# Differential self-attention with its combination two steps behind the scores

**Profiler page.** How to read it: one execution, slowest core, us unless ns; L and a number is a source line. 1 busy time by engine, 2 the same in 40 slices (tenths; PEclk the granted TensorE clock), 3 DMA queues, 4 the chain that set the end, 5 groups by cost and what they waited for, 6 DMA issues and landing times. The chain is left out here.

```text
span 1467.6 us, 19675 instructions
## 1 busy us (share of the span) xinstructions
PE 1433.6 (98%) x7272; PEld 1190.8 (81%) x7280; DVE 951.9 (65%) x1559; ACT 664.2 (45%) x1298; POOL 90.7 (6%) x132
## 2 busy tenths in 40 slices
PE   9999999999989999999999989999999999999998
PEld 7889888885669988888887878888888788888886
DVE  4883565628878524543553798887776576467898
ACT  6324222327776424433432665444455464444443
POOL 1000000000002001010000360000000000000011
PEclk9999999999999999999999999999999999999999
DMA  9212111102003611311231333664343797766463
GB/s 318 60 30 58 29 30 29 57 2 87 1 1 124 243 58 73 107 59 43 72 109 50 134 117 115 215 200 172 145 158 120 236 348 265 261 222 193 156 229 129
DMA packets 94606, 185.52 MB, mean 126 GB/s; under 512 B 10160, under 2 KB 28592, under 8 KB 92464
## 3 DMA queue, kind: packets, MB, share of 16 engines
q1 hardware_dynamic: 87312, 153.30, 31.0%
q10 hardware_dynamic: 7200, 30.97, 6.2%
HBM read 142.30 MB, written 41.94 MB: 126 GB/s over the span
## 5 line engine op out<-in xcount | busy, mean ns | idle before, releaser
L2179 PE MATMUL ps<-wh,oph 128*128 128x512 f32 (+1 forms) x576 | 216.0, 375 | 0.0
L2181 PE MATMUL ps<-wh,opl 128*128 128x512 f32 (+1 forms) x576 | 212.1, 368 | 0.0
L2180 PE MATMUL ps<-wl,oph 128*128 128x512 f32 (+1 forms) x576 | 211.9, 368 | 0.0
L2179 PE MATMUL ps<-d_ring 128*128 128x512 f32 x448 | 174.6, 390 | 2.1 <-DVE d_ring L2053 2.1
L2181 PE MATMUL ps<-d_ring 128*128 128x512 f32 x448 | 174.5, 390 | 0.0
L2180 PE MATMUL ps<-d_ring 128*128 128x512 f32 x448 | 174.3, 389 | 0.0
L775 POOL TENSOR_TENSOR rms<-stat,mhalf 128x1 f32<-128x1 f32 (+2 forms) x59 | 54.4, 924 | 1326.9 <-DVE stat L1388 1305.2
L2181 PEld LDWEIGHTS ps<-wh,opl 128*128 128x128 f32 x576 | 108.3, 188 | 19.2
L2180 PEld LDWEIGHTS ps<-wl,oph 128*128 128x128 f32 x576 | 108.4, 188 | 17.7
L2179 PEld LDWEIGHTS ps<-wh,oph 128*128 128x128 f32 x576 | 108.3, 188 | 17.7 <-ACT vt L968 0.2
L1306 ACT ACTIVATE d_ring<-left_raw 128x512 fp32r<-128x512 f32 x112 | 70.4, 629 | 96.6 <-PE ps L2181 74.2
(11 more groups left out here) (362 smaller groups left out, 2928.8 us busy)
## 6 DMA issues: line engine op xcount, KB each, us to landing
right_raw<-in_w_down_dram SPq DMA_DIRECT2D x128, 256.0 KB, 3.9
u_kept_s<-us SPq DMA_DIRECT2D x64, 256.0 KB, 2.2
left_raw<-u_kept_s SPq DMA_DIRECT2D x64, 256.0 KB, 2.8
w_blk<-in_w_up_blocks_dram ACTq DMA_DIRECT2D x14, 1024.0 KB, 5.6
left_raw<-u_kept_a SPq DMA_DIRECT2D x48, 256.0 KB, 3.0
raw<-in_w_in_dram SPq DMA_DIRECT2D x16, 512.0 KB, 3.9
u_kept_a<-u SPq DMA_DIRECT2D x24, 256.0 KB, 2.3
x_in<-in_x_dram SPq DMA_DIRECT2D x8, 512.0 KB, 9.2
```

Source lines behind the costliest of these rows:

```text
L2179: te.matmul(o, lh, rh, start=first, stop=False)
L2180: te.matmul(o, lh, rl, start=False, stop=False)
L2181: return te.matmul(o, ll, rh, start=False, stop=last)
```

**Timings so far.**

| what | value |
|---|---|
| time, median of 3 | 1467.37 us |
| profiled execution, span | 1467.6 us |
| TensorE busy, whole span | 1433.6 us, 98% |
| VectorE, ScalarE busy, whole span | 951.9 us (65%), 664.2 us (45%) |
| 340 to 430 us (90 us of self-attention): TensorE, VectorE, ScalarE busy | 83.85, 74.42, 65.95 us |
| maximum (L1657), 64 times in 334 to 446 us | 46.8 us, mean 752 ns |
| exponential (L1008), 64 times | 47.3 us, 368 to 1117 ns; its read of the sum, mean 205 ns |
| combination (L1667), 32 times | 26.2 us, 350 to 1285 ns |
| reciprocal (L1664) and ratio (L1665) ahead of it | mean 161 and 220 ns |
| copy of transposed probabilities (L1025), 48 times | 23.6 us, mean 491 ns |
| square of a memory tile (L848), 2 times | mean 1046 ns |
| ScalarE waiting for a maximum (L1657) | 20.6 us, 18 times |
| VectorE waiting for an exponential (L1008) | 15.0 us, 17 times |

**Computes.**

```python
# q, k: 4 heads x 2 components x 64; v: 4 heads x 128; 1024 tokens in 8 query blocks of 128
s = einsum('bhcqd,bhckd->bhcqk', qb, k) * scale      # c = 0, 1: the two components
s = where(causal, s, -inf)
p = softmax(s, axis=-1)
attn = p[:, :, 0] - lam * p[:, :, 1]                 # the combination
o = einsum('bhqk,bhkv->bhqv', attn, v)
...
mem_h = rms_norm(mem, norm_mem_kv)                   # 256 memory tokens, for cross-attention
```

**Change tried.** The combination of step n-2, instead of n-1, runs in iteration n, and the transposes, their copies and the products with the values each move one iteration later (n-3 and n-4). The probabilities get a third buffer. The pipeline has one iteration more. The memory tokens' squares move from iterations 6 and 7 to 24 and 25, their means to 25 and 26, and their normalisation to 27 and 28.

```diff
+MEM_AT = (24, 25)
-        probs = at("probs", "OPH", 0, [P, 2, 2, T])
-        probs_t = at("probs_t", "OPH", 16384, [P, 2, NT, P])
+        probs = at("probs", "OPH", 0, [P, 3, 2, T])
+        probs_t = at("probs_t", "OPH", 24576, [P, 2, NT, P])
@@ ScalarE @@
-                if n >= 2:
-                    act.wait_ge(comb_done, n - 1) if c else act.wait_ge(pt_done, PT_END[n - 2])
+                if n >= 3:
+                    act.wait_ge(comb_done, n - 2) if c else act.wait_ge(pt_done, PT_END[n - 3])
-            for n in range(NS + 3):
-                if n >= 2 and n - 2 < NS:
-                    probs_evac(n - 2, 0)
+            for n in range(NS + 4):
+                if n >= 3 and n - 3 < NS:
+                    probs_evac(n - 3, 0)
...
-                if n >= 3:
-                    k = n - 3
+                if n >= 4:
+                    k = n - 4
...
-                if n >= 2 and n - 2 < NS and steps[n - 2][0] >= 4:
-                    probs_evac(n - 2, 1)
+                if n >= 3 and n - 3 < NS and steps[n - 3][0] >= 4:
+                    probs_evac(n - 3, 1)
                 if n < NS:
                     attn_exp(n, 0)
                     attn_exp(n, 1)
-                if n in (6, 7):
-                    act.wait_ge(x_loaded[n - 6], 16 * 3)
-                    square(("mem", n - 6), m_in[:, n - 6, :], m_junk[:])
+                if n in MEM_AT:
+                    i = n - MEM_AT[0]
+                    act.wait_ge(x_loaded[i], 16 * 3)
+                    square(("mem", i), m_in[:, i, :], m_junk[:])
@@ VectorE @@
                 if n < NS:
                     attn_max(n, 0)
-                if 1 <= n <= NS:
-                    attn_comb(n - 1)
+                if 2 <= n <= NS + 1:
+                    attn_comb(n - 2)
                 if n < NS:
                     attn_max(n, 1)
...
-                if n == 8:
-                    for i in range(MT):
-                        squares(("mem", i))
-                        mean(("mem", i), D)
-                if n == 9:
+                if n - 1 in MEM_AT:
+                    i = n - 1 - MEM_AT[0]
+                    squares(("mem", i))
+                    mean(("mem", i), D)
+                if n - 3 in MEM_AT:
+                    i = n - 3 - MEM_AT[0]
                     dve.wait_ge(gain_b_loaded, 16)
-                    for i in range(MT):
-                        normalise(("mem", i), TR_MEM + i, m_in[:, i, :], gain_b[:], h_mem[:, i, :])
+                    normalise(("mem", i), TR_MEM + i, m_in[:, i, :], gain_b[:], h_mem[:, i, :])
@@ TensorE @@
-            for n in range(NS + 3):
+            for n in range(NS + 4):
...
                 if n < NS:
                     scores(n)
-                if 2 <= n < NS + 2:
-                    probs_transpose(n - 2, 0)
-                if n >= 3:
-                    k = n - 3
+                if 3 <= n < NS + 3:
+                    probs_transpose(n - 3, 0)
+                if n >= 4:
+                    k = n - 4
...
-                if 2 <= n < NS + 2 and steps[n - 2][0] >= 4:
-                    probs_transpose(n - 2, 1)
+                if 3 <= n < NS + 3 and steps[n - 3][0] >= 4:
+                    probs_transpose(n - 3, 1)
```

More of the change, by code:

```diff
@@ L1003, in attn_exp @@
                 act.wait_ge(mx_done[c], n + 1)
-                if n >= 2:
-                    act.wait_ge(comb_done, n - 1) if c else act.wait_ge(pt_done, PT_END[n - 2])
+                if n >= 3:
+                    act.wait_ge(comb_done, n - 2) if c else act.wait_ge(pt_done, PT_END[n - 3])
                 b = score_bank(steps[n][0], c)
                 src = ps[:, b:b + 2, :].rearrange("p b k -> p (b k)")
-                s.activation(probs[:, n % 2, c, 0:keys], src[:, 0:keys], ACT.Exp, bias=nmax[:, n % 2, c:c + 1],
+                s.activation(probs[:, n % 3, c, 0:keys], src[:, 0:keys], ACT.Exp, bias=nmax[:, n % 2, c:c + 1],
                              accum_out=sums[:, n % 4, c:c + 1]).then_inc(ex_done[c], 1)
@@ L1666, in attn_comb @@
                                              lam[:, 4:5], ALU.mult, ALU.mult))
-                v.scalar_tensor_tensor(probs[:, n % 2, 0, 0:keys], probs[:, n % 2, 1, 0:keys], ratio[:, n % 2:n % 2 + 1],
-                                       probs[:, n % 2, 0, 0:keys], ALU.mult, ALU.add).then_inc(comb_done, 1)
+                v.scalar_tensor_tensor(probs[:, n % 3, 0, 0:keys], probs[:, n % 3, 1, 0:keys], ratio[:, n % 2:n % 2 + 1],
+                                       probs[:, n % 3, 0, 0:keys], ALU.mult, ALU.add).then_inc(comb_done, 1)
             def o_mean(m):
@@ L2399, in probs_transpose @@
                     ins = te.transpose(ps[:, 6, (b % 4) * P:(b % 4 + 1) * P],
-                                       probs[:, k % 2, 0, b * P:(b + 1) * P], ident[:])
+                                       probs[:, k % 3, 0, b * P:(b + 1) * P], ident[:])
                 ins.then_inc(pt_done, 1)
-            for n in range(NS + 3):
+            for n in range(NS + 4):
                 if n == 2:
```

**After the run.** New time over old: 1.0131, so slower.

| | before | changed |
|---|---|---|
| time, median of 4 (lowest to highest) | 1468.05 us (1467.05 to 1469.22) | 1488.51 us (1485.32 to 1490.31) |
| ratio to before, 95% interval | | 1.0131, 1.0119 to 1.0143 |
| span of the profiled execution | 1467.6 us | 1486.6 us |
| first scores of self-attention to first product with the memory tokens | 333.10 to 444.56 us: 111.46 | 332.75 to 463.60 us: 130.85 |
| mean granted TensorE clock of the span | 0.997 | 0.991 |

The kernel is 1.3% slower. The 19.0 us between the two spans lie inside self-attention (130.85 - 111.46 = 19.39 us), and nothing later absorbs them.

A forecast was written before the change was run, and what follows sets the result against it. In self-attention no engine is full and a loop between engines sets the pace; what follows is bound by TensorE. The terms 15 - 2.6 + 1.2 + 1, about +15 us, gave 1482.5 us, range 1474 to 1488.

The forecast's parts named there:

- The loop and its length: Self-attention, pair of 640 and 128 keys: the loop from scores to next wide scores takes 6.2 us against 5.1.
- One lost microsecond for each pair: Self-attention: wider pairs also lose an estimated 1.0 us each; over 15 periods about 15 us.
- The memory norm, -2.6 and +1.2 us: Early steps lose most of TensorE's 2.6 us wait for the combination; a memory square enters the loop at step 24, +1.2.
- One microsecond of drain: Self-attention's pipeline: one more step adds about 1 us of drain.
- The way to the other side: Self-attention: the loop has more slack, TensorE loses most of 8.3 us of waits, about 1461 us; chance of faster 0.09.

**Why the prediction was right in its mechanism and short in its size.**

The forecast was slower, 1482.5 us with a range of 1474 to 1488. The kernel took 1488.51 us: the direction was right, and the time lies 0.5 us above the range. The measured ratio of 1.0131, put on the 1467.37 us that were known of the kernel before, gives 1486.6 us, inside it.

**The main cause is VectorE's order.** The change left the combination between the two maxima of a wide step and made it the wide one. A wide step's loop then runs scores, maximum, wide combination, maximum, wide exponential, copy of the first transposes, second transposes, next scores. Moving only the combination ahead of both maxima, into time when VectorE was idle waiting for scores, brought the changed kernel from 1488.51 to 1467.23 us, a ratio to before of 0.9989 (0.9979 to 0.9998), at the same depth. In the pair of 640 and 128 keys the loop from scores to scores went from 5.10 us before to 6.14 us, and with that one move to 4.98 us.

**The loop and its length: right.** The prediction summed it to 6.2 us for a pair of 640 and 128 keys, against 5.10 before; the trace shows 6.14 us. That the copy of the first transposes and the second transposes belong to it was right as well: with the next wide scores put ahead of them the kernel took 1477.70 us.

**One lost microsecond for each pair, 15 us together: about right.** Against the kernel in which only the memory norm was moved, the stage grew by 5.04 us in steps 0 to 8, 4.40 in 8 to 16, 4.50 in 16 to 24 and 3.34 in 24 to 30. Less 1.98 and 1.43 us in the first and the last of them, which were gone in the profile of a kernel where the clock stayed up, that is 13.9 us. The forecast had carried the loss of one pair over to the wider ones without working it out; steps 8 to 24 bear it out with 1.1 us a pair.

**The memory norm, -2.6 and +1.2 us: right in sign, and small.** Moved alone it took 2.78 us from steps 8 to 16 and put 1.94 us on steps 24 to 30; the whole kernel came out at a ratio of 0.9994 (0.9984 to 1.0003). That the first figure came so near is luck. The forecast took the 2.6 us that TensorE waited for combinations as delays of the early steps, but in the kernel before they are two waits, and only one lies there:

```profile
376.42 0.55 PE L2399 MATMUL ps<-ident,probs 128*128 128x128 f32 x3 [1.19 <-DVE probs L1667]
437.92 0.66 PE L2399 MATMUL ps<-ident,probs 128*128 128x128 f32 x4 [1.43 <-DVE probs L1667]
```

With the memory norm alone moved, the first is gone and the second stays, also at 1.43 us (437.16 us).

**One microsecond of drain: the step itself cost less, the end of the stage more.** From the scores of step 30 to the first product with the memory tokens the changed kernel took 16.12 us, and the one with only the memory norm moved 13.38: 2.7 us. With the combination ahead of both maxima, at the same depth, it was 13.69 us, so one more step is worth 0.3 us. With the memory norm back in its old place the changed kernel took 14.80 us there, at a granted clock of 1.00. So about 1.1 of the 2.7 us are the loop once more, and 1.3 us are the clock, at 0.50 from 454 to 457 us: a product of five blocks took 2.36 us there, and 1.34 us in the kernel with the combination first.

**The missing term: the clock.** The prediction priced TensorE's new idle time as idle time only, and took every operation at the durations of the kernel before. In the changed kernel TensorE stood idle 1.63 us ahead of the first transposes of the pipeline. The granted clock fell to 0.50, 1.2 GHz of 2.4, while these ran, and they took 0.91 in place of 0.66 us; after another 2.04 us of idle time the next scores took 3.52 in place of 1.99 us. The kernel before has 20 spare transposes ahead of the scores of step 2, and so has the changed one, but the first transposes now wait in iteration 3, where there are none. With 34 spare transposes put there, steps 0 to 8 took 1.98 us less and the kernel 1485.07 us, 3.4 us less. The other 1.43 us lie in steps 24 to 30, where nothing was added. In the changed kernel's profile a second dip, behind an idle 2.16 us where the memory square delayed the copy, made the scores of step 26 take 2.51 in place of 1.35 us; the other profile has the same idle time without the dip, and why is open. The Trainium skill ("TensorE: Matmul & The Clock Gate", Part 1) states that the idle state is 1.2 GHz and that activity releases it to 2.4; the two levels in this trace, 0.50 and 1.00, agree.

By these differences between profiles, and so as an estimate, the 19.4 us of the stage are 15.0 of loop (13.9 and 1.1), 4.7 of clock (1.98, 1.43 and 1.3), 0.3 of the extra step and -0.6 of the memory norm (110.83 - 111.46). The clock is the one term that the forecast had at nothing.

**The way to the other side, 1461 us if the old wait for fresh exponentials was the true limit: it did not come.** VectorE's waits for exponentials did nearly vanish, from 15.0 to 0.6 us, and the kernel got slower all the same. Even with the combination in the best place tried, the deeper pipeline ends only 0.1% under before, and its stage takes 110.91 us against 110.83 us with the memory norm alone moved. The Trainium skill ("Perfetto Trace Analysis", Optimization Strategy) says that a gap that keeps repeating can mean too few buffers. Here a gap of 1.35 us ahead of TensorE's second transposes repeated with a third buffer in place, and another order on VectorE brought it to 0.65 us.

A step of my own in the experiments failed too. Putting both maxima ahead of the combination, I expected 1468 to 1473 us and measured 1481.10 us. I had followed the combination to the second maximum and not to its other reader, the first transposes, which then waited for it.

**What to carry to other kernels.**

Before moving a stage of a software pipeline one step back, write down for each engine what its list then holds between two operations of a recurring loop, and sum the loop with the durations of the rows. Where wide and narrow steps alternate, a shift by one step swaps them, and a long operation can land where a short one stood. A deferred operation with all inputs ready belongs where its engine waits anyway, ahead of the operation that waits, and not in its old slot; follow every reader of its result. Where the sum says that TensorE will stand idle in new places, look at the granted clock there as well.

**What the runs showed of the hardware.**

The granted clock reacted to short idle stretches of TensorE, but not to each of the same length. The lines are the transposes behind an idle stretch, first two of the changed kernel, then the same two places where it had only the memory norm put back (344.33) and where it had only the spare transposes added (431.99):

```profile
344.14 0.91 PE L2402 MATMUL ps<-ident,probs 128*128 128x128 f32 x4 [1.63 <-DVE probs L1670]
433.44 0.66 PE L2402 MATMUL ps<-ident,probs 128*128 128x128 f32 x2 [2.16 <-ACT probs_t L1027]
...
344.33 0.66 PE L2401 MATMUL ps<-ident,probs 128*128 128x128 f32 x4 [1.64 <-DVE probs L1669]
431.99 0.41 PE L2402 MATMUL ps<-ident,probs 128*128 128x128 f32 x2 [2.16 <-ACT probs_t L1027]
```

In the first two the clock was at 0.50, in the last two at 1.00; with the memory norm back it fell only at 347 us, behind a further 2.29 us of idle time. In the changed kernel idle times of 1.36 and 1.35 us ahead of 426.03 and 447.25 us left it at 1.00, and the next one of 1.35 us, ahead of 453.38 us, was followed by 0.50. These rows give no length of an idle stretch that decides it.

The dips also differ between runs of one kernel: of the four runs of the changed kernel the one with a mean granted clock of 0.994 took 1485.32 us, and the three with 0.991 took 1488.43 to 1490.31 us. So a single profile of such a dip doesn't price it.

The 34 spare transposes took time in which TensorE was waiting in any case, and cost nothing that shows: the scores of step 4 began at 348.16 us (first scores at 333.26) against 348.10 us (first scores at 332.75).
